# Low parts of five query tiles: subtracted on TensorE and copied by ScalarE instead of subtracted on VectorE

**Trace summary.** How to read it: one execution, slowest core, us unless ns; L and a number is a source line. 1 busy time by engine, 2 the same in 40 slices (tenths; PEclk the granted TensorE clock), 3 DMA queues, 4 the chain that set the end, 5 groups by cost and what they waited for, 6 DMA issues and landing times.

```text
span 848.3 us, 16108 instructions
## 1 busy us (share of the span) xinstructions
PE 796.8 (94%) x6504; PEld 764.1 (90%) x6504; DVE 489.2 (58%) x1069; ACT 327.6 (39%) x723; POOL 122.2 (14%) x177
## 2 busy tenths in 40 slices
PE   6999998898989977899999999999999999999994
PEld 6999888765979977888899999999999999999994
DVE  5677646686674697655556655566556554222423
ACT  5424766421462335554334333333333332122312
POOL 0377104230007420000352000000000000000000
PEclk9999998999989999999999999999999999999997
DMA  9314325282658476884223332323332332422212
GB/s 273 87 51 114 89 76 184 89 282 64 207 195 297 139 234 215 266 312 129 75 84 91 101 98 77 100 78 98 100 100 80 96 89 84 133 88 85 78 44 101
DMA packets 141888, 109.94 MB, mean 130 GB/s; under 512 B 8951, under 2 KB 133840, under 8 KB 138735
## 3 DMA queue, kind: packets, MB, share of 16 engines
q1 hardware_dynamic: 134951, 90.32, 34.6%
q0 software_dynamic: 3104, 14.68, 5.2%
q10 hardware_dynamic: 3760, 3.92, 1.4%
HBM read 103.93 MB, written 5.20 MB: 129 GB/s over the span
## 4 chain that ended last, share of the span: by engine, by line
PE 62%; DVE 5%; POOL 3%; issue 3%; DMA 2%; ACT 2%; ACTq 0%; POOLq 0%; DVEq 0%
PE ps L2098 19%; PE ps L2100 19%; PE ps L2099 19%; POOL accx L866 1%; POOL sqx L865 1%; DVE prod L1876 1%; PE ps L2607 1%; DVE wlo L1490 1%; PE ps L2464 1%; DMA q_by<-q_rows 1%; PE ps L2562 1%; PE ps L2564 1%; PE ps L2563 1%; DMA wraw<-in_w_out_dram 1%; DMA wraw<-in_w_mk_dram 1%
## 5 line engine op out<-in xcount | busy, mean ns | idle before, releaser
L2098 PE MATMUL ps<-B_hi,whi 128*128 128x260 f32 x992 | 282.2, 284 | 2.7 <-DVE cT L1528 1.5
L2100 PE MATMUL ps<-B_hi,wlo 128*128 128x260 f32 x992 | 281.0, 283 | 0.0
L2099 PE MATMUL ps<-B_lo,whi 128*128 128x260 f32 x992 | 280.6, 283 | 0.0
L1490 DVE TENSOR_TENSOR wlo<-wraw,whi 128x512 fp32r<-128x512 f32 (+1 forms) x262 | 178.1, 722 | 161.3 <-ACT whi L989 158.7
L989 ACT ACTIVATE whi<-wraw 128x512 fp32r<-128x512 f32 (+1 forms) x262 | 147.1, 611 | 198.2 <-PE ps L2100 149.5
L2098 PEld LDWEIGHTS ps<-B_hi,whi 128*128 128x128 f32 x992 | 187.2, 189 | 3.4 <-issue 3.3
L2100 PEld LDWEIGHTS ps<-B_hi,wlo 128*128 128x128 f32 x992 | 187.7, 189 | 0.0
L2099 PEld LDWEIGHTS ps<-B_lo,whi 128*128 128x128 f32 x992 | 187.5, 189 | 0.1
L2099 PE MATMUL ps<-h_lo,whi 128*128 128x260 f32 x352 | 99.7, 283 | 0.0
L2098 PE MATMUL ps<-h_hi,whi 128*128 128x260 f32 x352 | 99.4, 282 | 0.0
L2100 PE MATMUL ps<-h_hi,wlo 128*128 128x260 f32 x352 | 99.4, 282 | 0.0
(11 more groups left out here) (423 smaller groups left out, 1224.9 us busy)
## 6 DMA issues: line engine op xcount, KB each, us to landing
wraw<-in_w_gate_dram SPq DMA_DIRECT2D x22, 512.0 KB, 3.8
wraw<-in_w_up_dram SPq DMA_DIRECT2D x22, 512.0 KB, 3.8
kv_slot<-in_cache_mem_k_dram SPq DMA_DIRECT2D x8, 1024.0 KB, 8.8
kv_slot<-in_cache_mem_v_dram SPq DMA_DIRECT2D x8, 1024.0 KB, 7.3
wraw<-in_w_down_dram SPq DMA_DIRECT2D x16, 512.0 KB, 3.6
wraw<-in_w_out_dram SPq DMA_DIRECT2D x14, 512.0 KB, 4.7
wraw<-in_w_in_dram SPq DMA_DIRECT2D x9, 512.0 KB, 4.0
wraw<-in_w_xq_dram SPq DMA_DIRECT2D x8, 512.0 KB, 6.0
```

Of the source, the lines that this page charges most:

```text
L1490: return dve.tensor_tensor(dst, src, high.bitcast(F32), ALU.subtract)
L2098: pe.matmul(dst, left[0], right[0], start=first, stop=False)
L2099: pe.matmul(dst, left[0], right[1], start=False, stop=False)
L2100: return pe.matmul(dst, left[1], right[0], start=False, stop=last)
```

**Old kernel.**

- time, median of 3 runs: 852.55 us (851.54 to 854.74)
- profiled execution, its own time: 850.1 us
- its span in the trace: 848.3 us
- PE busy: 796.8 us (94%)
- DVE busy: 489.2 us (58%)
- ACT busy: 327.6 us (39%)
- POOL busy: 122.2 us (14%)

**Task.**

```python
def mem_attend(h, mk, mv, w_xq, w_xo):
    B, T = h.shape[:2]
    q = (h @ w_xq).reshape(B, T, MEM_HEADS, MEM_HEAD_DIM)
    s = jnp.einsum('bthd,bmhd->bhtm', q, mk).astype(jnp.float32) * MEM_SCALE
    p = jax.nn.softmax(s, -1).astype(mv.dtype)
    o = jnp.einsum('bhtm,bmhd->bthd', p, mv).reshape(B, T, MEM_HEADS * MEM_HEAD_DIM)
    return o @ w_xo

xp = xp + mem_attend(rmsnorm(xp, norm_x[l]), mk, mv, w_xq[l], w_xo[l])                             # prompt
xs = xs + mem_attend(rmsnorm(xs, norm_x[l]), cache_mem_k[l], cache_mem_v[l], w_xq[l], w_xo[l])     # sample
```

**Change tried.** For query tiles 3 to 7, PE adds a matmul of `minus_x` (minus the identity) by `q_hi` to the bank that still holds the tile, one half tile later than the tile itself, which leaves the low part there, and ACT copies it to `q_lo`. ACT also copies the sample columns to `qcs` for these tiles. DVE does neither for them. Tiles 0 to 2 stay as they were. `minus_x` takes the place of `perm` in SBUF and is made by ACT ahead of the tiles. The helpers `rest_high` and `rest_low` (ACT) were there before, for other tensors.

```diff
+M_REST = 3
-    o += [("xq", m, f) for m in range(KD) for f in (0, 1)]
+    o += [("xq", m, f) for m in range(M_REST) for f in (0, 1)]
...
# ACT
+            def query_low(m, f):
+                c0, c1 = PROMPT[f]
+                rest_low(("xq", m, f), q_lo[:, m, c0:c1], full(act, ("xq", m, f))[:, 0:c1 - c0])
+
+            act.activation(minus_x[:, :], ident[:, :], ACT.Copy, scale=-1.0).then_inc(minus_made, 1)
             for m in range(KD):
                 split_w(S_XQ + m + 2)
...
                 for f, (c0, c1) in enumerate(PROMPT):
-                    high(("xq", m, f), q_hi[:, m, c0:c1], full(act, ("xq", m, f))[:, 0:c1 - c0])
+                    b = full(act, ("xq", m, f))
+                    if m < M_REST:
+                        high(("xq", m, f), q_hi[:, m, c0:c1], b[:, 0:c1 - c0])
+                        continue
+                    if f:
+                        act.activation(qcs[:, m, :], b[:, TH - NB:TH], ACT.Copy).then_inc(qcs_late, 1)
+                    rest_high(("xq", m, f), q_hi[:, m, c0:c1], b[:, 0:c1 - c0])
+                    if m > M_REST or f:
+                        query_low(*((m, 0) if f else (m - 1, 1)))
...
+            query_low(KD - 1, 1)
             key_tile(0)
             query_rows(3)
...
# DVE
-                for f, (c0, c1) in enumerate(PROMPT):
+                for f, (c0, c1) in enumerate(PROMPT if m < M_REST else []):
...
# PE
+            def minus_queries(m, f):
+                c0, c1 = PROMPT[f]
+                pe.wait_ge(rest_hi, REST["xq", m, f] + 1)
+                pe.matmul(held["xq", m, f], minus_x[:, :], q_hi[:, m, c0:c1], start=False, stop=True,
+                          skip_group_check=True).then_inc(rest_left, 1)
+
             def query_rows(h):
                 b = out(("qt", h))
-                pe.wait_ge(qcs_set, 2 * h + 2)
+                pe.wait_ge(qcs_set, min(2 * h + 2, M_REST))
+                if 2 * h + 2 > M_REST:
+                    pe.wait_ge(qcs_late, 2 * h + 2 - M_REST)
...
-                    ins = tile(("xq", m, f), S_XQ + m, B(c0, c1), last_low=("xo1", KD - 1, f) if m == 0 else None)
+                    tile(("xq", m, f), S_XQ + m, B(c0, c1), last_low=("xo1", KD - 1, f) if m == 0 else None)
+                    if m >= M_REST:
+                        held["xq", m, f] = ps[:, BANK["xq", m, f] % RING, 0:PROMPT[f][1] - PROMPT[f][0]]
+                    if (m, f) == (M_REST, 0):
+                        pe.wait_ge(minus_made, 1)
+                    elif m >= M_REST:
+                        minus_queries(*((m, 0) if f else (m - 1, 1)))
...
             key_tile(0)
+            minus_queries(KD - 1, 1)
             query_rows(3)
```

More of the change, by code:

```diff
@@ L273, in rest_order @@
     return ([("kn", h) for h in range(NH)] + [("un", h, f) for h in range(NH) for f in (0, 1)] +
-            [("v", t) for t in range(4)])
+            [("v", t) for t in range(4)] + [("xq", m, f) for m in range(M_REST, KD) for f in (0, 1)])
 ROOTS = ["n1", "nkv", "nq", "mem", "nxs", "nx", "nf", "nz"]
@@ L326, in build @@
         ident = keep("ident", [P])
+        o_perm = where["at"]
         perm = keep("perm", [P])
+        minus_x = at("minus_x", [P], F32R, o_perm)
         mask = keep("mask", [P])
@@ L548, in build @@
         mask_made = sem("mask_made")
+        minus_made = sem("minus_made")
         qrs_set = sem("qrs_set")
@@ L568, in build @@
         sig_set = sem("sig_set")
-        qcs_set = sem("qcs_set")
+        qcs_set, qcs_late = sem("qcs_set"), sem("qcs_late")
         q_out = [sem(f"q_out{h}") for h in range(NH)]
@@ L614, in freed @@
                 copied(eng, key[1])
+            elif key[0] == "xq" and key[1] >= M_REST:
+                eng.wait_ge(rest_lo, REST[key] + 1)
             elif key[0] in BY_LOW:
@@ L2570, in mem_scores @@
                 split(("mm", 2 * h + 1))
+                if 2 * h + 1 >= M_REST:
+                    pe.wait_ge(rest_lo, REST["xq", 2 * h + 1, 1] + 1)
                 for ip in (0, 1):
```

**Estimate beforehand.** PE bounds the query tiles; from the key tiles PE waits for DVE. Of 3.7 us off DVE, 2.2 are spent waiting; +0.8 - 0.75 is about zero, PE's 1.1 us hidden: 852.6 us, range 849.3 to 855.6.

**Effect.** The kernel needs nearly the same time, 0.28% more.

| | before | after |
|---|---|---|
| time, median of 14 runs each | 852.13 us (849.54 to 854.74) | 854.14 us (852.41 to 856.93) |
| ratio after to before, 95% interval | | 1.0028 (1.0016 to 1.0041) |
| profiled execution, its own time | 850.1 us | 853.8 us |
| its span in the trace | 848.3 us | 852.0 us |
| DVE busy | 489.2 us | 485.3 us |

DVE lost 3.9 us of work and the kernel became about 2.4 us slower by the ratio (0.28%), 2.0 us by the medians. The two profiled executions lie 3.7 us apart, more than the medians. Of that, 1.01 us is there before the first group of cached scores starts, at 287.31 in place of 286.30 us. The high part of query tile 0 on ACT already comes 1.10 us later (267.56 for 266.46 us), before any added matmul.

What follows compares the result with a forecast made beforehand.

Steps and rivals of the forecast that it cites:

- That DVE's time on tiles 4 to 6 is spent waiting: Ahead of the fourth group: DVE arrives about 2.2 us earlier and spends that waiting for the load of the queries.
- The start of the fourth group: On DVE: about 303.4 in place of 302.57 us, 0.8 us later, for seven added matmuls ahead of PE's sum of squares.
- That tile 7's 0.75 us come off behind the group: On DVE after the fourth group's start: 0.75 us saved, making +0.8 - 0.75, about zero, at key tile 2's low part.
- That PE's 1.1 us fall into its waits for DVE: On PE: the ten added matmuls, 10 x 0.114 = 1.1 us, fall into time PE spends waiting for DVE.
- The case for a gain: Fourth group's load not held by the sum: DVE keeps 3 us, time about 848 us; faster by over 0.5%: chance 0.09.

**Why the prediction was right, and which term was mis-sized.**

The time lay inside the range and within 0.5%, as forecast (852.6 us, 849.3 to 855.6). It came out 0.28% slower (854.14 against 852.13 us, ratio 1.0028, interval 1.0016 to 1.0041), where the likeliest case was no change. The range, 0.4% to either side, was wide enough to hold a slowdown that the sum itself did not have; the mechanism was right and one term was too small.

**Main cause.** DVE multiplies the cached keys by the sample queries group by group. The load of the fourth group's queries is issued on POOL behind the clearing of a buffer that shares its memory with the squares, and the clearing waits for PE's sum of squares, behind query tile 6. DVE came to the fourth group early and waited there for 3.98 us, where it had waited for 0.22, and the group started 1.87 us later than before. With the clearing put behind two more groups' loads, and all else of the change kept, that wait was gone and the changed kernel took 851.16 in place of 854.14 us, 0.998 (0.9961 to 1.0) of the time before in place of 1.0028. The same move in the kernel before gave nothing, 853.0 us, 1.0011 (0.9992 to 1.0029). So the slowdown is neither the ten matmuls nor ACT's copies as such; both were still there when it was gone. With the clearing late in both kernels, the one with the change had the lower median, 851.16 against 853.0 us (10 runs each; their ranges overlap). That PE's sum holds the group was shown apart: two matmuls put ahead of the sum in the kernel before, and nothing else, made the group start 0.51 us later.

**That DVE's time on tiles 4 to 6 is spent waiting: right.** The prediction had 2.2 us of DVE's work vanish ahead of the fourth group, since its load already arrived last. DVE was done with the instruction ahead of the group 1.89 us earlier (14.16 us after the first group in place of 16.05). The 3.98 us are the 0.22 of before, these 1.89, and the 1.87 by which the group came later.

**The start of the fourth group: the term that was mis-sized.** The prediction put it 0.8 us later, for seven added matmuls ahead of the sum. Counted from the first group, it came 1.87 us later. The clearing moved by 0.95 us for the 0.8 forecast. (The 0.114 us of a matmul, 44 in 5 us, counts matmuls that reach over the ends of the window; starts lie 0.12 us apart, which makes seven 0.84 us.) The other 0.91 us are the load itself, 4.47 us in place of 3.56. The prediction had left it at its old length. DVE, early by two tiles, frees the raw weight buffer earlier, and 512 KB of weights are now issued 0.55 us ahead of the queries in place of 1.86 us behind them. That the overlap lengthened the load is argued from the traces: with the change made for tile 7 alone the weights came 1.95 us behind the queries, and the load took 3.74 us. No run took the overlap away alone.

**That tile 7's 0.75 us come off behind the group: right.** From the fourth group's start to the low part of key tile 2's weights (the third tile of the memory keys, for which PE waits) took 7.74 us in place of 8.49. With the change made for tile 7 alone that low part came 0.64 us earlier. The sum therefore was +1.87 - 0.75 = +1.12 us where the prediction had about zero.

**That PE's 1.1 us fall into its waits for DVE: right as far as shown.** The changed kernel with the clearing moved has all ten matmuls and is not slower than the kernel before (0.998, 0.9961 to 1.0).

**What is left.** From +1.12 us at key tile 2 the difference was +1.33 us at the first exponential of the memory scores and +2.69 us at the end, counted from the first group in the two traces. The step between is not settled. Traces scatter here without the change too: the kernel before with only the clearing moved had key tile 2's low part 0.31 us earlier and the first exponential 0.52 us later than the kernel before itself. A part of it may be TensorE's clock, of which 1.00 is 2.4 GHz and 0.50 is 1.2 GHz. Windows (length, busy us of PE, PEld, DVE, ACT, POOL, then clock and DMA) of the kernel before:

```profile
315.00:355.00 40.00, 29.72 (x224) 28.83 (x223) 27.90 (x86) 18.65 (x45) 2.15 (x4) 0.91 0.79 256
```

of the changed one:

```profile
315.00:355.00 40.00, 31.15 (x213) 30.50 (x211) 29.40 (x96) 17.05 (x38) 2.15 (x4) 0.83 0.83 274
```

and of the kernel before with only the clearing moved:

```profile
315.00:355.00 40.00, 30.31 (x204) 29.68 (x203) 28.14 (x88) 16.56 (x39) 2.15 (x4) 0.83 0.80 255
```

In this stretch PE has waits, and was busy for only 7.3 (before) and 8.3 us (changed) of the 15 us from 330 to 345. The mean clock of 0.91 is about 7 us at the lower level, that of 0.83 about 14. But 0.83 stands in the other five traces alike, two of them of kernels without the change: the trace of the kernel before is the one that differs. Over all timed runs the mean clock of a launch went from 0.972 to 0.984 in the kernel before and in the changed one. So the lower clock is not shown to come from the change, and its share of the 2.4 us cannot be told from one trace of each.

**The case for a gain** (about 848 us if the sum did not hold the load) had the right mechanism. With the hold taken away the kernel took 851.16 us against 852.4 before, about a third of the gain of 4 us: the lead of DVE was 1.92 us at key tile 2 (24.76 - 22.84), of which 0.71 us was left at the first exponential (47.99 - 47.28), as DVE then waited for the high parts of weights.

**What to carry to other kernels.**

Before moving work off a busy engine, follow that engine to its next wait and ask what releases it: here a load, held on a third engine's queue behind a clearing that needed a result of the very engine the work was moved to. If the work is moved to the engine that releases the wait, the change can lose even where the receiving engine's own added time is hidden. Look also at what the freed engine triggers earlier: here a 512 KB weight load that then ran beside the load everybody waited for.

**What the runs showed of the hardware that was not expected.**

A matmul of minus the identity costs PE as much as any other in the stream. Timeline of PE in the kernel after:

```profile
295.98 0.28 PE L2120 MATMUL ps<-B_hi,wlo 128*128 128x260 f32 x1
296.10 0.28 PE L2534 MATMUL ps<-q_hi,minus_x 128*128 128x252 f32 x1
296.22 0.28 PE L2118 MATMUL ps<-B_hi,whi 128*128 128x260 f32 x1
```

The starts lie 0.12 us apart with it as without it. Seven of them ahead of the sum put it back by 0.85 us: counted from PE's sum of squares of the sample rows, behind query tile 0, it starts 36.22 us later (299.43 - 263.21) in place of 35.37 (297.46 - 262.09). ACT's copy of a low part takes 0.37 to 0.40 us, nearly as long as DVE's subtraction (0.41 to 0.42 us).

The load of the queries took 4.47 us with the weight load issued 0.55 us ahead of it, and 3.56 and 3.74 us with it 1.86 and 1.95 us behind. The order of the two issues thus went with about 0.8 to 0.9 us, as much as the seven matmuls on the path; that the order is the cause is argued, not tested alone.
